# Griffin-style encoder block on eight cores: twelve token tiles transposed by DMA, weight loads, statistics and PSUM banks reordered

**Profiler page.** The page is one execution under the profiler, slowest core; times in us unless marked ns, Lnnn a source line. Parts: engine busy times, 40 slices in busy tenths (PEclk is TensorE's granted clock), DMA queues, the critical chain, the costliest instruction groups (busy, mean ns, idle before and its releaser), DMA issues.

```text
span 2452.6 us, 39356 instructions; the slowest of 8 cores (2445.7 to 2452.6 us)
## 1 busy us (share of the span) xinstructions
PE 2366.0 (96%) x12358; PEld 1126.6 (46%) x12358; DVE 1403.2 (57%) x2148; ACT 1084.9 (44%) x1711; POOL 742.8 (30%) x783
## 2 busy tenths in 40 slices
PE   5999999999999999999899998999999999999998
PEld 3544555444444555555444443444444444444443
DVE  4543665744434676766734444877788777832222
ACT  2213444455543575656632322555555555511111
POOL 4432554233322030312243332444444433300000
PEclk9999999999999999999899999999999999999999
DMA  8644774522212323222569865232222221355552
GB/s 200 197 114 100 143 145 111 146 65 69 74 35 52 53 44 53 48 49 45 100 164 198 219 180 145 59 80 69 69 70 75 62 54 53 104 180 176 176 192 100
DMA packets 215161, 261.73 MB, mean 107 GB/s; under 512 B 90992, under 2 KB 171760, under 8 KB 210864
## 3 DMA queue, kind: packets, MB, share of 16 engines
q1 hardware_dynamic: 195616, 217.00, 30.4%
q0 software_dynamic: 19344, 42.21, 11.0%
HBM read 197.31 MB, written 95.42 MB: 119 GB/s over the span
## 4 chain that ended last, share of the span: by engine, by line
PE 49%; issue 6%; ACT 6%; DVE 6%; POOL 3%; ACTq 0%; DVEq 0%; POOLq 0%
PE ps L37 45%; ACT cv L1614 3%; PE ps L1077 3%; DVE cv L1622 2%; DVE ca L1622 2%; POOL ab L1537 2%; PE ps L1060 1%; ACT ca L1602 1%; POOL at L989 1%; DVE c0v L1622 0%; PE ps L1055 0%; ACT pT L1154 0%; ACT rl L1136 0%; DVE hT L1429 0%; DVE ca L1662 0%
## 5 line engine op out<-in xcount | busy, mean ns | idle before, releaser
L37 PE MATMUL ps<-t_uT,wua 128*128 128x512 bf16 x1408 | 334.3, 380 | 6.8 <-DVE hT L1429 6.8
L37 PE MATMUL ps<-t_uT,wuv 128*128 128x512 bf16 x1408 | 333.6, 380 | 3.2 <-DVE cv L1622 0.2
L1537 POOL TENSOR_TENSOR ab<-sa,cv 128x512 bf16<-128x512 f32 x154 | 195.8, 1272 | 372.2 <-DVE cv L1622 306.4
L1622 DVE SCALAR_TENSOR_TENSOR cv<-ps,t_vecs,cv 128x512 f32<-128x512 f32 (+1 forms) x352 | 218.4, 662 | 126.3 <-ACT cv L1614 126.3
L37 PE MATMUL ps<-wd,actt 128*128 128x512 bf16 x1280 | 286.7, 379 | 3.3 <-DVE ca L1622 3.3
L37 PEld LDWEIGHTS ps<-t_uT,wuv 128*128 128x128 bf16 x1408 | 134.3, 98 | 182.6 <-issue 32.9
L37 PEld LDWEIGHTS ps<-t_uT,wua 128*128 128x128 bf16 x1408 | 138.1, 98 | 174.1 <-issue 9.0
L1622 DVE SCALAR_TENSOR_TENSOR ca<-ps,t_vecs,ca 128x512 f32<-128x512 f32 (+1 forms) x352 | 217.2, 659 | 0.3 <-ACT ca L1602 0.3
L1574 ACT ACTIVATE sa<-ca 128x512 f32<-128x512 f32 x154 | 97.3, 632 | 266.8 <-DVE ca L1622 136.9
L37 PEld LDWEIGHTS ps<-wd,actt 128*128 128x128 bf16 x1280 | 125.2, 98 | 154.6 <-issue 3.7
L1235 DVE TENSOR_TENSOR pT<-pT,E 128x1024 bf16<-128x1024 bf16 (+1 forms) x192 | 137.3, 715 | 89.0 <-ACT pT L1154 89.0
(11 more groups left out here) (158 smaller groups left out, 3681.2 us busy)
## 6 DMA issues: line engine op xcount, KB each, us to landing
act_scr<-ab SPq DMA_DIRECT2D x20, 1024.0 KB, 3.9
t_xt<-x SPq DMA_DIRECT2D x32, 512.0 KB, 6.0
xt<-x SPq DMA_DIRECT2D x32, 512.0 KB, 4.9
h_scr<-hT SPq DMA_DIRECT2D x32, 512.0 KB, 5.5
ht<-h_scr SPq DMA_DIRECT2D x32, 512.0 KB, 3.8
out<-ot SPq DMA_DIRECT2D x32, 512.0 KB, 2.7
v_scr<-t_vt SPq DMA_DIRECT2D x96, 128.0 KB
vb<-v_scr SPq DMA_DIRECT2D x12, 1024.0 KB, 6.7
```

The costliest lines, as they stand in the source:

```text
L37: ins = e.matmul(out, lhsT=l, rhs=m, start=(i == 0), stop=(i == n - 1))
L1537: e.tensor_tensor(out=ab[b][:, tt * 512:(tt + 1) * 512], in0=sa[k % NSA][:], in1=buf(n, cv, c0v)[:], op=ALU.mult).then_inc(p_ab, 1)
L1622: return e.scalar_tensor_tensor(out=c[:, lo:hi], in0=ps[:, src:src + hi - lo], scalar=vcol(wcol), in1=c[:, lo:hi], op0=ALU.mult, op1=ALU.add)
```

**Timings so far.**

| what | us or share |
|---|---|
| median of 3 runs (lowest to highest) | 2789.32 (2452.89 to 2903.35) |
| the profiled execution: its time | 2454.12 |
| its span on the slowest core (all cores 2445.7 to 2452.6) | 2452.6 |
| TensorE busy | 2366.0 (96%) |
| VectorE busy | 1403.2 (57%) |
| ScalarE busy | 1084.9 (44%) |
| GpSimd busy | 742.8 (30%) |
| TensorE busy in the first 60 us | 34.3 |
| mean granted TensorE clock, all cores | 0.987 to 0.990 |

**Computes.**

```python
u = rms_norm(x, g1)
proj = u @ w_in            # conv a, conv gate, q, k, v, gate logits
z = conv_a * sigmoid(conv_gate)
z = silu(layer_norm(depthwise_conv(z, conv_w, conv_b)))   # width 31
conv_out = z @ w_conv_out
# dilated window attention in 3 head groups, softmax-weighted over the groups
attn_out = attn @ w_attn_out
merged = sigmoid(g_A) * conv_out + sigmoid(g_B) * attn_out
h = x + merged @ w_out
up = depthwise_conv(rms_norm(h, g2) @ w_up, ffn_w, ffn_b)  # width 3
a, val = split(up)
h = h + (silu(a) * val) @ w_down                           # D_FF = 2816
y = rms_norm(h, g_final)
```

**Patch.** Odd token tiles from 9 to 31 (twelve of 32) go from xs into uT by a transposing DMA on SyncE's queue, and VectorE multiplies them by g1 in place; the other tiles are transposed by TensorE as before. The second and third part of w_v are asked for when GpSimd comes to tiles 3 and 7 and not to tiles 0 and 1. In the mixing tail, the statistics matmuls of the tile after the next stand after chain 4 and not 5, and `ln_stat` behind the product of chain 5 and not behind all eight. In stage 4 h alternates between two pairs of banks (4 and 5, 6 and 7), the scaling of a tile comes behind the sum of the next one, and its transposing DMA one tile later; the first up chain no longer waits for the last h. In stage 6 the halves of a tile lie four banks apart, and VectorE adds each half when its own chain is done.

```diff
             lrstd = sb(st, "rstdl", [128, 512], F32)
             d_vecs = sem("vecs_landed")
+            d_tr = [sem("r1_uT_landed%d" % i) for i in range(2)]
             d_xt = [sem("x_landed%d" % i) for i in range(4)]
             d_wv = [sem("wv_landed%d" % i) for i in range(3)]
             d_wt = [sem("conv_taps_landed%d" % i) for i in range(NWT)]
...
                 return dap(t, (c * 128 + o0 * 8) * S_LEN, [[NM, 128], [8 * S_LEN, n], [1, NM]])
+            def by_dma(i):
+                return i >= 9 and i % 2 == 1
+            def n_tr(i):
+                return i + 1 if i < 9 else 9 + (i - 8) // 2
+            def tr_bank(i):
+                return TR_[(n_tr(i) - 1) % 2]
             def s1_sp(e):
+                def to_channels(i):
+                    e.wait_ge(p_xs, i + 1)
+                    e.dma_start_transpose(out=uT[:, :, i * 128:(i + 1) * 128], in_=xs[i % 4][:]).then_inc(d_tr[i % 4 // 2], 16)
                 def v_store(k):
                     i, n = piece(k)
                     if on_act(k):
...
                     if i >= 4:
                         e.wait_ge(p_xs, i - 3)
                     e.dma_start(out=xt[i % 4][:], in_=token_rows(x_d.tensor, i, D)).then_inc(d_xt[i % 4], 16)
+                    if i >= 4 and by_dma(i - 4):
+                        to_channels(i - 4)
                     while tr_before(stored) <= i - 4:
                         v_store(stored)
                         stored += 1
                 for k in range(stored, NVA):
+                    if k == stored:
+                        to_channels(29)
+                    if k == stored + 3:
+                        to_channels(31)
                     v_store(k)
                 for c in range(8):
                     z_store(c, 0)
...
                     h = q % 2
                     if q == 0:
-                        e.wait_ge(t_tr, 32)
+                        e.wait_ge(v_back, 32)
                     if q < 2:
                         e.dma_start(out=wgA[:, 4 * h:4 * h + 4], in_=w_gA_d[:, 4 * h:4 * h + 4]).then_inc(d_wgA, 16)
                     else:
...
                            channel_multiplier=0).then_inc(p_iota, 1)
                 for i in range(32):
                     j = i % 2
-                    if i in (0, 1):
-                        n = 1 + i
+                    if i in (3, 7):
+                        n = (i + 1) // 4
                         e.dma_start(out=wv[:, :, n * 512:(n + 1) * 512], in_=w_v_d[:, :, n * 512:(n + 1) * 512]
                                     ).then_inc(d_wv[n], 16)
                     if i in (20, 24):
...
                     e.wait_ge(p_var, i + 1)
                     e.tensor_tensor(out=rstd[j][:], in0=std[j][:], in1=neghalf[:], op=ALU.pow).then_inc(p_rstd, 1)
                     e.wait_ge(p_rstd, i + 1)
-                    if i >= 4:
-                        e.wait_ge(t_tr, i - 3)
+                    if i >= 4 and by_dma(i - 4):
+                        e.wait_ge(d_tr[i % 4 // 2], 16 * ((i - 13) // 4 + 1) if i % 4 == 1 else 16 * ((i - 15) // 4 + 1))
+                    elif i >= 4:
+                        e.wait_ge(t_tr, n_tr(i - 4))
                     e.tensor_scalar(out=xs[i % 4][:], in0=xt[i % 4][:], scalar1=rstd[j][:], scalar2=1.0,
                                     op0=ALU.mult, op1=ALU.mult).then_inc(p_xs, 1)
                 for c in range(8):
...
             def s1_pe(e):
                 def tr(i):
+                    if by_dma(i):
+                        return
                     e.wait_ge(p_xs, i + 1)
                     if i >= 2:
-                        e.wait_ge(v_back, i - 1)
-                    transposes(e, xs[i % 4], TR_[i % 2]).then_inc(t_tr, 1)
+                        e.wait_ge(v_back, i - 1 if i < 10 else 8 if i == 10 else i - 3)
+                    transposes(e, xs[i % 4], tr_bank(i)).then_inc(t_tr, 1)
                 def v_piece(k):
                     i, n = piece(k)
...
                         if 1 <= dc < 6:
                             gate(tt, dc + 2)
                         conv_out(tt, dc)
-                        if dc == 5 and tt + 2 < 8:
+                        if dc == 4 and tt + 2 < 8:
                             stats(tt + 2)
             def s1_act(e):
...
             def s1_dve(e):
                 def back(i):
-                    e.wait_ge(t_tr, i + 1)
-                    norm_back(e, i, V_G1, TR_[i % 2]).then_inc(v_back, 1)
+                    if by_dma(i):
+                        e.wait_ge(d_tr[i % 4 // 2], 16 * ((i - 9) // 4 + 1) if i % 4 == 1 else 16 * ((i - 11) // 4 + 1))
+                        e.tensor_tensor(out=uT[:, :, i * 128:(i + 1) * 128], in0=uT[:, :, i * 128:(i + 1) * 128],
+                                        in1=cap(vcol(V_G1), [[1, 8], [0, 128]]), op=ALU.mult).then_inc(v_back, 1)
+                    else:
+                        e.wait_ge(t_tr, n_tr(i))
+                        norm_back(e, i, V_G1, tr_bank(i)).then_inc(v_back, 1)
                 def v_evict(k):
                     e.wait_ge(t_v, k + 1)
...
                         if tt + 1 < 8 and dc < 4:
                             norm(tt + 1, 2 * dc)
                             norm(tt + 1, 2 * dc + 1)
-                    if tt + 2 < 8:
-                        ln_stat(tt + 2)
+                        if dc == 5 and tt + 2 < 8:
+                            ln_stat(tt + 2)
             with nc.Block() as blk:
                 blk.tensor(s1_pe)
...
             a_gb, a_sq3 = sem("gateB_done"), sem("r2_square_done")
             v_tm, v_h, v_xs3 = sem("gated_done"), sem("h_done"), sem("r2_xs_done")
             p_mg, p_std3, p_rstd3 = sem("merged_done"), sem("r2_var_done"), sem("r2_rstd_done")
-            AO_, GB_, H_ = (0, 1), (2, 3), 4
+            AO_, GB_, H_ = (0, 1), (2, 3), (4, 6)
             def order3(gate_piece, out_piece, back_piece):
...
                     if i + 2 < 32:
                         e.dma_start(out=xt[i % 2][:], in_=token_rows(x_d.tensor, i + 2, D)).then_inc(d_x3[i % 2], 16)
                     e.dma_start(out=token_rows(h_scr, i, D), in_=hT[i % 2][:]).then_inc(d_h[i % 2], 16)
-                    to_channels(i)
-            def h_bank(i):
-                return AO_[0] if i in (29, 31) else H_
+                    if i >= 1:
+                        to_channels(i - 1)
+                to_channels(31)
             def s4_pe(e):
                 def gate_piece(tt, dc):
...
                         e.wait_ge(d_wo, 32)
                     if j == 0:
                         e.wait_ge(p_mg, 8 * (tt + 1))
-                    if i == 29:
-                        e.wait_ge(v_tm, 64)
-                    if i >= 1:
-                        e.wait_ge(v_h, i if i < 29 else i - 1)
+                    if i >= 2:
+                        e.wait_ge(v_h, i - 1)
                     ins = None
                     for half in range(2):
-                        ins = mm_chain(e, bank(h_bank(i) + half),
+                        ins = mm_chain(e, bank(H_[i % 2] + half),
                                        [(mg[b][:, kc, j * 128:(j + 1) * 128], wo[:, kc, half * 512:(half + 1) * 512])
                                         for kc in range(8)])
                     ins.then_inc(t_h, 1)
...
                     if i >= 2:
                         e.wait_ge(d_h[j], 16 * (i // 2))
                         e.wait_ge(a_sq3, i - 1)
-                    e.tensor_tensor(out=hT[j][:], in0=ps[:, h_bank(i) * 512:(h_bank(i) + 2) * 512], in1=xt[j][:],
+                        e.wait_ge(v_xs3, i - 1)
+                    e.tensor_tensor(out=hT[j][:], in0=ps[:, H_[j] * 512:(H_[j] + 2) * 512], in1=xt[j][:],
                                     op=ALU.add).then_inc(v_h, 1)
+                def scale_piece(i):
+                    j = i % 2
                     e.wait_ge(p_rstd3, i + 1)
                     if i == 0:
                         e.wait_ge(d_g2, 16)
...
                     e.scalar_tensor_tensor(out=xs[j][:], in0=hT[j][:], scalar=rstd[j][:], in1=g2[:],
                                            op0=ALU.mult, op1=ALU.mult).then_inc(v_xs3, 1)
-                order3(gate_piece, out_piece, lambda i: None)
+                order3(gate_piece, out_piece, lambda i: scale_piece(i - 1) if i >= 1 else None)
+                scale_piece(31)
             def s4_act(e):
                 def gate_piece(tt, dc):
...
                     e.wait_ge(v_h, i + 1)
                     if i >= 2:
                         e.wait_ge(p_std3, i - 1)
+                    if i >= 1:
+                        e.wait_ge(a_sq3, i)
                     e.activation(out=junk[:], in_=hT[j][:], func=AF.Square, accum_out=ssq[j][:]).then_inc(a_sq3, 1)
                 order3(gate_piece, out_piece, lambda i: None)
...
                     tsl = slice(tt * 512, (tt + 1) * 512)
                     if tt == 0:
                         e.wait_ge(d_wua[b], 16 * (i // 2 + 1))
-                    if n < RING:
```

(36 more changed lines are left out.)

**Outcome.** The edit cost 1.0% of the run time.

The change made the kernel slower by 1.0%: the ratio to the kernel before is 1.0103, with a 95% interval of 1.006 to 1.0146. Over six runs of each, the median is 2482.82 us (2472.52 to 2820.01) after and 2499.03 us (2452.1 to 2903.35) before. These spreads hold executions in which the cores of one die or of both had a lower granted clock, and the ratio leaves those out. The profiled execution after took 2477.7 us, against 2454.1 us before.

The account below looks back on a forecast made before the run. TensorE was taken to bound the kernel, busy 2366.0 of 2452.6 us. Terms 8 + 8 + 5 + 7 + 2.5 + 0.5 = 31 us off 2454.1 gave 2423 us, range 2404 to 2446 us.

Parts of the forecast that it names:

- The step that failed: From 60 to 140 us: transposing DMAs fall where the DMA share is 0.70, tiles wanted many pieces later; 8 us gained.
- strongest way to a slower end: Twelve transposing DMAs, x and v stores fill DMA engines, hold xs buffers; TensorE starves some 45 us: 2476 us; slower 0.04.
- The 8 us: From 60 to 140 us, TensorE busy throughout: taking away 96 of 256 transposes, 21.2 us in all, is worth 8 us.
- The other terms: Gains besides the transposes: start 8, mixing tail 5, waits for h 7, ahead of down 2.5, tail about 0.5 us.
- the start (w_v later): At the start, later requests for w_v's second and third part bring x sooner: 8 of 19.5 us of waits back.
- the mixing tail: TensorE's 11.5 us of waits for the gate there: statistics two chains earlier take back 5 us.
- the banks of stage 4: Where up begins behind the last h: new banks take away 7 of 8.5 us in two waits for h.
- down's start: TensorE's 3.3 us wait ahead of down falls by 2.5 us.
- the tail: At the kernel's end, after down: adding the halves apart shortens it by about 0.5 us.

**Why the prediction was wrong.**

The forecast was 2423 us, 1.3% faster; the kernel took 2477.7 us in the profiled execution and was 1.0% slower (ratio 1.0103, interval 1.006 to 1.0146).

**The main cause.** The twelve transposing DMAs, as the change places them, cost about 48 us (2477.7 - 2429.97): the kernel with all of the change but them took 2429.97 us, with a ratio to before of 0.9899, and with the DMAs alone in it the kernel before took 2506.02 us against 2454.93 (ratio 1.0209). They cost that by order. SyncE issues a tile's DMA behind the store of a piece of v, which waits for VectorE to evict the piece (copy it out of its PSUM bank); the next instruction on VectorE is the scaling of that tile. Each landing (median 6.5 us from issue, up to 11.5), and the store and the load that SyncE issues ahead of it, are then a wait of VectorE: 100.0 us in eleven waits on the first core. Evictions of v stop meanwhile, so that TensorE finds no free bank (36.7 us up to 300 us) and stores, loads of x and further DMAs come late. With eleven of the same DMAs issued earlier, by two tiles as a rule, VectorE waited 13.2 us and the kernel took 2433.72 us; with only the scaling moved behind four to six more pieces of v it waited 9.4 us and the kernel took 2431.36 us.

**Where the 50 us went on TensorE.** The gated linear unit began at 216.8 us with the DMAs as placed and at 166.3 us with them issued earlier, for the same count of instructions. Of these 50.5 us, TensorE's idle time is 37.4 us (216.8 - 150.79 against 166.3 - 137.72), and 13.1 us are busy time: the mean granted clock up to there was 0.92 and not 1.00, and the mean matmul of v took 406 and not 382 ns. The row in which TensorE was busy for only 10.55 of 20 us (140 to 160 us) has a granted clock of 0.74. That the waits brought the clock down is read from these rows side by side; no run held the two apart.

**The step that failed.** The prediction said that the DMAs "fall where the DMA share is 0.70" and that "the tiles are wanted many pieces later", and took 8 us for the transposes that TensorE no longer makes. TensorE does want them many pieces later. VectorE's fixed program wanted them at once, and the prediction looked at the consumer of the scaled tile, not at the instruction that waits for the DMA. Where it counted 8 us gained, the gated linear unit began 50.6 us later than with all transposes on TensorE (216.8 against 166.2 us). Its strongest way to a slower end had the right place (60 to 140 us), a price near the truth (45 us) and the wrong mechanism: the DMA engines did not fill, and its 2476 us came close to the measured 2477.7 us by luck. Their share from 60 to 140 us fell to 0.60, since everyone waited; GpSimd waited for one of the four xs buffers for only 0.3 us in all.

**The 8 us, even with the landing hidden, were not there.** With the DMAs issued earlier, TensorE's busy time up to the unit fell from 142.83 to 137.72 us, by 5.1 us and not 8, but its idle time rose from 23.4 to 28.6 us, and the unit began at 166.3 us against 166.2 us with all transposes on TensorE. The DMA share over this stretch rose from 0.74 to 0.95 and was 0.97 from 60 to 140 us, against 0.74; TensorE's waits for scaled tiles rose from 7.8 to 11.7 us. What makes the scaled tiles late stays open. If the full DMA engines do, the loads of x do not show it: their median from issue to landing was 6.4 us against 6.7. SyncE's queue is the other candidate: each transposing DMA took 1.2 to 5.5 us of it to issue, and it stood 15.6 us waiting for scaled tiles ahead of these DMAs, with loads of x behind; the last load of x went out at 144.1 and not 138.2 us. With only VectorE's scaling moved later there was no such wait and that load went out at 139.0 us, yet the waits for scaled tiles were 10.7 us and the unit began at 166.5 us. No run took either away by itself. The Trainium skill, VectorE: DVE Perf Modes, section Rules for kernel authors, says for a 128 x 128 transpose: "Use TensorE if PSUM dest is OK; xbar DMA otherwise". The trace does not speak against it: the unit began at 166.2 us with TensorE and at 166.3 us with the DMAs at their best, so the DMAs gained nothing.

**The other terms held, without the DMAs.** All the rest was forecast at 23 us and measured at 25 us (2454.93 to 2429.97). On the first core, whose span fell by 29.3 us (2449.2 to 2419.9), that kernel against before:

- the start (w_v later) was forecast at 8 us and gave 6.7 us: the unit begins at 166.2 and not 172.9 us. Only 4.7 us of this are waits, which the forecast meant (for scaled tiles 13.2 to 7.8 us, for w_v 6.3 to 7.0 us); the rest goes with a granted clock of 0.98 before and 1.00 after up to there, which it did not count;
- the mixing tail was forecast at 5 us and gave 8.4 us from its first gate to the first q and k matmul (244.8 to 236.4 us); six of its seven waits for the gate are gone, 11.5 to 4.2 us;
- the banks of stage 4 were forecast at 7 us and gave 9.6 us from its first gate to the first up matmul (288.3 to 278.7 us); the wait for the last h of 6.8 us is gone;
- down's start was forecast at 2.5 us and gave 1.9 us (624.7 to 622.8 us from the first up to the first down matmul), and the tail at 0.5 us and gave 0.7 us.

**What to carry to other kernels.**

When a transfer takes over work that an engine did, find the instruction that waits for it, on its own engine, and look at what stands between it and the issue in the two programs: if the issuing queue waits for that same engine first, the whole landing lies on the path, however late the data is used. Either issue the transfer a few steps ahead or move the waiting instruction a few steps back; here each was worth some 45 us, and neither cost more than a few lines. And price the transfer in its queue's time to issue and in the share of the DMA engines before counting the freed engine time as a gain.

**What the runs showed of the hardware.**

A transposing DMA used far more of the DMA engines' time than its bytes suggest. The DMA queues of the first core up to 170 us, of the kernel without transposing DMAs in this stage (packets, MB, share of the 16 engines):

```profile
q1 hardware_dynamic: 14832, 26.40, 52.8%
...
t_xt<-x SPq DMA_DIRECT2D x32, 512.0 KB, 6.7
...
```

and of the kernel that issues the transposing DMAs earlier:

```profile
q1 hardware_dynamic: 27504, 29.55, 72.1%
...
t_xt<-x SPq DMA_DIRECT2D x32, 512.0 KB, 6.4
...
t_uT<-t_xs SPq DMA_TRANSPOSE x12, 6.4
...
```

The twelve added 3.15 MB in 12,672 packets, and the share rose by 19.3% of 170 us, 32.8 us of all 16 engines; if all of the rise is theirs, that is an estimate of 2.7 us each. The kernel with VectorE's scaling moved later has 72.5% in the same row, or 2.8 us each. The 2.7 us are about 96 GB/s of busy time, where the other 26.40 MB moved at 294 GB/s (26.40 MB in 52.8% of 170 us). A transposed tile of 256 KB landed in the same 6.4 us as a load of 512 KB. The Trainium skill, Advanced Engine Details and Errata, section X-Bar Transpose (TRN2), says that transposing DMAs are as fast as regular ones; for these 128 x 1024 bf16 tiles from SBUF to SBUF, beside loads and stores, the rows say otherwise by this estimate, and the measurement decides.
